# A 32x32 block triangular solve moved from GpSimd to VectorE, in a one-core decoder-layer kernel

### What does this kernel compute?

```
proj = xn @ w_in                                   # q, k, v, z, a, b, ... split by columns
qkv, new_qkv = causal_dwconv(concat(q, k, v), s_qkv, qkv_conv_w); qkv = silu(qkv)
kk = einsum('bhncd,bhnsd->bhncs', k, k)
A = where(strict, beta[..., :, None] * kk * decay, 0.0)
rhs = concatenate([v * beta[..., None], k * (beta * exp(G))[..., None]], axis=-1)
sol = triangular_solve(eye + A, rhs, left_side=True, lower=True)
u, w = sol[..., :Dv], sol[..., Dv:]                # then a scan over the chunks
```

### Which lines change?

The 31 pivots leave GpSimd's program and go to VectorE's, four behind each of the splits of steps 11 to 18 (three in the last), ahead of the evacuation where the step has one. Steps 13 (`qn`) and 15 (`qkt`) keep their work, ahead of the pivots. The used slots of `sol` are handled as two chains, the even and the odd ones, whose instructions alternate; each waits for the one before the last on a semaphore of its own, instead of for the last. In the first four pivots there is one chain. Where VectorE reaches step 11 it waits for `blk`.

```diff
-    def settle(self, eng):
-
-        v = self.base + self.k
+    def settle(self, eng, but=0):
+
+        v = self.base + self.k - but
         eng.wait_ge(self.sem, v if self.it is None else self.it * self.per + v)
...
+        PER_PIECE = 4
+        for n in range(-(-(SB - 1) // PER_PIECE)):
+            b = 11 + n
+            DVE_STEP["cur"][b] = DVE_STEP["cur"].get(b, ()) + (f"solve{n}",)
...
-            def solve(grp):
-
-                pool.wait_ge(g["blk_in"], grp * 64 + 64)
-                pool.sem_inc(pool_passed, 1)
-                mine.inc(pool.tensor_copy(sol[:, :, :], unit[:, :, :]))
-                for j in range(SB - 1):
-                    n, m = SB - 1 - j, j // 4 + 1
-                    mine.settle(pool)
-                    mine.inc(pool.tensor_tensor(prod[:, 0:m, 0:n], blk[:, j, j + 1:SB].unsqueeze(1).to_broadcast([P, m, n]),
-                                                sol[:, 0:m, j:j + 1].to_broadcast([P, m, n]), ALU.mult))
-                    mine.settle(pool)
-                    mine.inc(pool.tensor_tensor(sol[:, 0:m, j + 1:SB], sol[:, 0:m, j + 1:SB], prod[:, 0:m, 0:n], ALU.add))
-                mine.settle(pool)
-                pool.sem_inc(g["solved"], 1)
...
-                solve(grp)
...
+            chain = Count(solve_self)
...
+                elif slot.startswith("solve"):
+                    n0 = int(slot[5:]) * PER_PIECE
+                    if n0 == 0:
+                        dve.wait_ge(g["blk_in"], gr * 64 + 64)
+                        chain.inc(dve.tensor_copy(sol[:, :, :], unit[:, :, :]))
+                    for j in range(n0, min(n0 + PER_PIECE, SB - 1)):
+                        n, m = SB - 1 - j, j // 4 + 1
+                        parts = [slice(r, m, 2) for r in range(min(m, 2))]
+                        for i, hc in enumerate(parts):
+                            k = len(range(m)[hc])
+                            chain.settle(dve, but=1 if len(parts) == 2 and (j > 4 or i) else 0)
+                            chain.inc(dve.tensor_tensor(prod[:, hc, 0:n], blk[:, j, j + 1:SB].unsqueeze(1).to_broadcast([P, k, n]),
+                                                        sol[:, hc, j:j + 1].to_broadcast([P, k, n]), ALU.mult))
+                        for hc in parts:
+                            chain.settle(dve, but=len(parts) - 1)
+                            chain.inc(dve.tensor_tensor(sol[:, hc, j + 1:SB], sol[:, hc, j + 1:SB], prod[:, hc, 0:n], ALU.add))
+                    if n0 + PER_PIECE >= SB - 1:
+                        chain.settle(dve)
+                        dve.sem_inc(g["solved"], 1)
```

More of the change, by code:

```diff
@@ L239, in trunk @@
         act_self, dve_self, pool_self = sem("act_self"), sem("dve_self"), sem("pool_self")
+        solve_self = sem("solve_self")
         pool_passed, dve_passed = sem("pool_passed"), sem("dve_passed")
```

### What did one profiled run look like?

One profiled execution on the slowest core, in us unless ns is written; L12 is line 12 of the kernel. 1 busy time (PEld: TensorE's weight loads), 2 busy tenths in 40 slices (PEclk: granted clock), 3 DMA queues, 4 the chain that ended last, 5 costly groups with the idle time before them and its releaser, 6 DMA issues.

```text
span 2787.2 us, 54613 instructions
## 1 busy us (share of the span) xinstructions
PE 2666.2 (96%) x21133; PEld 2624.0 (94%) x21133; DVE 1656.3 (59%) x2851; ACT 1327.5 (48%) x2010; POOL 452.5 (16%) x845
## 2 busy tenths in 40 slices
PE   6999999999999999999999999999999999999997
PEld 4999999999999999999999999999999999999997
DVE  4747576666757474633345555456766656676664
ACT  4536454454536363433343443344565545665553
POOL 1325161515334251000000000000110000100000
PEclk9999999999999999989999999999999999999998
DMA  5545464545555454766655555746998567985542
GB/s 166 161 135 152 130 181 114 171 136 150 151 150 151 135 160 129 212 174 201 192 157 182 173 166 181 237 137 190 312 309 257 180 195 237 314 276 187 168 160 83
DMA packets 441662, 505.23 MB, mean 181 GB/s; under 512 B 19521, under 2 KB 421690, under 8 KB 438658
## 3 DMA queue, kind: packets, MB, share of 16 engines
q1 hardware_dynamic: 415264, 415.42, 49.2%
q0 software_dynamic: 25664, 87.47, 9.8%
q10 hardware_dynamic: 578, 0.19, 0.0%
HBM read 477.10 MB, written 26.49 MB: 181 GB/s over the span
## 4 chain that ended last, share of the span: by engine, by line
PE 58%; DMA 2%; POOL 1%; ACT 1%; DVE 1%; issue 1%; DVEq 0%; ACTq 0%; SPq 0%; POOLq 0%
PE bank L675 58%; DMA raw<-in_w_o 1%; POOL sol L546 1%; POOL prod L543 1%; ACT xhi L963 0%; DMA raw<-in_w_ffn_down 0%; ACT whi L949 0%; DVE wlo L1236 0%; DVE h L1644 0%; DMA blk<-blk_scratch 0%; DMA raw<-in_w_ple_gate 0%; PE bank L924 0%; DVE xlo L1264 0%; DMA DT<-sol_scratch 0%; DMA sol_scratch<-sol 0%
## 5 line engine op out<-in xcount | busy, mean ns | idle before, releaser
L675 PE MATMUL bank<-xhi,whi 128*128 128x264 f32 x5520 | 1610.7, 292 | 32.6 <-DVE wlo L1236 14.5
L675 PE MATMUL bank<-xlo,whi 128*128 128x264 f32 x5520 | 1585.2, 287 | 0.0
L675 PE MATMUL bank<-xhi,wlo 128*128 128x264 f32 x5520 | 1581.9, 287 | 0.0
L1236 DVE TENSOR_TENSOR wlo<-raw,whi 128x1024 fp32r<-128x1024 f32 x828 | 1012.0, 1229 | 816.8 <-ACT whi L949 815.3
L949 ACT ACTIVATE whi<-raw 128x1024 fp32r<-128x1024 f32 x828 | 872.5, 1058 | 903.4 <-PE bank L675 813.7
L675 PEld LDWEIGHTS bank<-xhi,whi 128*128 128x128 f32 x5520 | 1058.6, 192 | 38.6 <-issue 31.2
L675 PEld LDWEIGHTS bank<-xlo,whi 128*128 128x128 f32 x5520 | 1058.8, 192 | 2.6 <-issue 1.9
L675 PEld LDWEIGHTS bank<-xhi,wlo 128*128 128x128 f32 x5520 | 1056.2, 191 | 0.0
L675 PE MATMUL bank<-ahi,whi 128*128 128x264 f32 x704 | 200.7, 285 | 2.0 <-DVE wlo L1236 2.0
L675 PE MATMUL bank<-ahi,wlo 128*128 128x264 f32 x704 | 200.8, 285 | 0.0
L675 PE MATMUL bank<-alo,whi 128*128 128x264 f32 x704 | 200.4, 285 | 0.0
(11 more groups left out here) (280 smaller groups left out, 1893.8 us busy)
## 6 DMA issues: line engine op xcount, KB each, us to landing
raw<-in_w_in SPq DMA_DIRECT2D x356, 512.0 KB, 3.9
raw<-in_w_ffn_gate SPq DMA_DIRECT2D x88, 512.0 KB, 4.9
raw<-in_w_ffn_up SPq DMA_DIRECT2D x88, 512.0 KB, 4.8
raw<-in_w_ffn_down SPq DMA_DIRECT2D x96, 384.0 KB, 2.9
raw<-in_w_gdn_out SPq DMA_DIRECT2D x64, 512.0 KB, 3.3
chunkS<-in_state_gdn POOLq DMA_DIRECT2D x16, 1024.0 KB, 8.0
raw<-in_w_sconv_out SPq DMA_DIRECT2D x32, 512.0 KB, 3.3
raw<-in_w_o SPq DMA_DIRECT2D x32, 512.0 KB, 3.3
```

The source lines that it names most:

```text
L675: return pe.matmul(out, lhsT, rhs, start=start, stop=stop)
L1236: dve.tensor_tensor(wlo[:, at_ % SPLIT, :, :], raw[:, at_ % RAW, :, :], f32(whi[:, at_ % SPLIT, :, :]), ALU.subtract).then_inc(lo_ready, 1)
```

### How long did it take before?

| | |
|---|---|
| median of 3 runs | 2784.99 us |
| the profiled execution | 2788.91 us, span 2787.2 us |
| TensorE matmuls busy | 2666.2 us (96%), 21133 instructions |
| VectorE busy | 1656.3 us (59%), 2851 instructions |
| ScalarE busy | 1327.5 us (48%) |
| GpSimd busy | 452.5 us (16%), 845 instructions |
| GpSimd `sol` additions (L546), 248 | 127.6 us, 514 ns each |
| GpSimd `prod` products (L543), 248 | 109.6 us, 442 ns each |

### Did it help?

The edit cost 0.54% of the run time.

The changed kernel takes 2805.85 us (median of 8 runs, 2796.94 to 2806.34), the kernel before, beside it, 2790.28 us: a ratio of 1.0054 with a 95% interval of 1.0041 to 1.0068, that is about 15 us slower. One run of the kernel before took 3781.94 us, a third longer than the others, and the ratio leaves it out. In a later comparison it was 2803.86 against 2792.94 us, a ratio of 1.0040 (1.0028 to 1.0051). The profiled executions have spans of 2787.2 us before and 2804.8 us after, 17.6 us apart.

What follows compares the result with a forecast made beforehand. TensorE was taken to bound the stage: held up 7.1 us or a little more and gaining 3.75 us, it loses 3.4 to 4.6 us a group, about 32 us in all, giving 2817 us, range 2790 to 2848 us.

Steps and rivals of the forecast that it cites:

- That TensorE waits 3.75 us a group for the solution, and that the change wins it all: TensorE's stop for the solution, once a group: 30.0 us over eight groups, 3.75 us each, all the change can win.
- That a pivot takes two dependent steps of 0.22 us, since the second chain only fills the first one's latency: Each pivot on VectorE: two dependent small operations of 0.22 us, the second chain hidden in the first's latency, 0.45 us.
- That VectorE is late by 9.6 us where TensorE wants the silu of v1 or the split behind it: VectorE ahead of piece 19's split: pivots 9 us, copy 0.4, wait for blocks 1.1, less 0.9 idle, 9.6 us late.
- The wait for `blk`, put at 1.1 us: VectorE's wait for the blocks ahead of the split of piece 19, from 1005.54 to 1006.67 us in group 7: 1.1 us.
- That 2.5 us of slack leave a hold-up of 7.1 us or a little more: Piece 19's split ends some 2.5 us before TensorE wants it, so 9.6 us of delay holds TensorE up 7.1 us.
- That the delay arrives by the split of piece 19, or the silu of v1: VectorE's delay holds TensorE up at piece 19's split by 7.1 us, or a little more by the silu of v1.
- the net: Per group, TensorE's hold-up by VectorE less the 3.75 us gained: 3.4 to 4.6 us lost, about 32 us in all.

### Why was the prediction right in its direction and twice too large?

The main cause, outright: 31 pivots of 0.41 to 0.48 us each went onto VectorE, which had hardly any idle time between the triangular matrices (step 6) and the convolution of v1 (step 15), and that held TensorE up by 45.5 us in eight groups, where the solve on GpSimd had held it up by 30.0 us. With the pivots left out 42.7 of the 45.5 us went and the kernel took 2753 us, against 2804 to 2806 us with them. With all 31 pivots behind steps 13 to 18 and not 11 to 18, where VectorE never waited for `blk`, TensorE was still held up by 41.6 us.

- **That TensorE waits 3.75 us a group for the solution, and that the change wins it all: right.** The row `DT<-sol_scratch: 30.0, 8` is gone.
- **That a pivot takes two dependent steps of 0.22 us, since the second chain only fills the first one's latency: right.** The copy and 20 pivots ahead of the convolution of v1 took 9.3 us in group 7 (9.4 had been estimated). With a single chain a pivot took only about 0.05 us more, so the alternation, half of the change's idea, bought 0.5 us a group.
- **That VectorE is late by 9.6 us where TensorE wants the silu of v1 or the split behind it: about right, with some luck.** The convolution of v1 ended 7.4 us late in group 7, and 9.2 us late on average over the eight groups. Two terms were mis-sized, and in opposite directions. The wait for `blk`, put at 1.1 us, did not occur in groups 4 and 7 and came to 17.7 us in the other six, 2.2 us a group. And the durations of VectorE's present work were taken from a trace in which GpSimd was solving beside it. With GpSimd idle that work took 0.84 us less in group 7: 9.27 of copy and pivots, less 0.92 of former idle time, 0.07 of an earlier start and 0.84 gives 7.44 us. About 0.7 of the 0.84 us are shorter operations; the rest is that neighbouring operations overlap by their ends where idle time stood between them before. When GpSimd was kept as busy as before beside the changed kernel, the time grew by some 40 us. Most of that is the pivots themselves: the copy and 20 pivots took 13.1 us in group 7 and not 9.3, which makes some 30 us in eight groups, an estimate from this one group.
- **That 2.5 us of slack leave a hold-up of 7.1 us or a little more: the step that missed.** TensorE's waits came to 45.5 / 8 = 5.7 us a group, 3.5 us less than the delay (2.2 to 4.8 us less, by group; 7.4 and 4.4 us in group 7). TensorE's clock, which the sum left out, explains part of it: between the stall for `EG` (what step 13, `qn`, computes) and the transposes that want the silu of v1 its matmuls ran at the lower clock in six of the eight groups, 1.6 us lost on average, and a slower TensorE uses up delay without waiting. That leaves 1.9 us of slack. With the pivots behind steps 13 to 18, where no stall stood ahead of the silu, 6.8 us of delay became 5.2 us of waiting, a slack of 1.6 us.
- **That the delay arrives by the split of piece 19, or the silu of v1: half right.** It never came by the split. 33.8 us came at `qn` behind piece 14, which the prediction had not named, and 11.7 us at the silu. The sum of the waits depended on it little: with the pivots moved behind `qn` the wait there vanished and the one for the silu rose to 41.6 us.

So by the waits the net was 5.7 - 3.75 = 1.9 us a group and not 3.4 to 4.6: 15 us in all and not 32. Where a small difference is taken between two large terms, a third too much in one of them (4 + 3.75 = 7.75 us for 5.7) doubles the result.

That the two engines get in each other's way is seen best on GpSimd in the kernel before. Its products ranged from 211 to 1372 ns, and the long ones lie beside VectorE's splits. One that started 0.10 us behind a split took 1.26 us and ended 0.13 us after it; the next took 0.38 us, and one beside VectorE's evacuation out of a bank 0.30 us. The Trainium skill, page "SBUF — State Buffer", section "SBUF: two separate sides", says that VectorE and GpSimd share one pair of ports, and that when a VectorE operation has two SBUF inputs and GpSimd's reads SBUF, whichever starts first holds the pair for its whole instruction and the other waits. For the splits, which have two SBUF inputs, the traces agree:

```profile
L543 POOL TENSOR_TENSOR prod<-blk,sol x248: 211/305/1372, 116.0 to 1041.5; 128x60 f32<-128x60 f32 x12, 128x54 f32<-128x54 f32 x8, 128x66 f32<-128x66 f32 x8, 128x28 f32<-128x28 f32 x8
...
1012.19 1.23 DVE L1236 TENSOR_TENSOR wlo<-raw,whi 128x1024 fp32r<-128x1024 f32 x1 [0.50 <-ACT whi L949]
...
1012.29 1.26 POOL L543 TENSOR_TENSOR prod<-blk,sol 128x52 f32<-128x52 f32 x1
...
1014.32 0.38 POOL L543 TENSOR_TENSOR prod<-blk,sol 128x50 f32<-128x50 f32 x1
...
1020.02 0.30 POOL L543 TENSOR_TENSOR prod<-blk,sol 128x60 f32<-128x60 f32 x1
```

What stays open: why the kernel before took 2773 us in the comparison that held the kernel without pivots and 2790 to 2793 us in the others. No profile of it was taken there, and the changed kernel did not run in that one. So against the kernel before on the same chip, leaving out the pivots gained 20 us, where TensorE's waits fell by 27.5 us, and the main cause rests on TensorE's waits. Kernels that ran in that comparison with all 31 pivots, in other places, took 2801 and 2808 us, 48 and 55 us more than the one without.

### What carries over to other kernels?

Before work is moved to a free engine's neighbour, look at the idle time of that neighbour in the very stretch between the step that feeds the work and the next thing the bottleneck wants from it, not at its share of the span: VectorE was 59% busy, and had 0.9 us free in the 20 us that mattered. In the three places that were tried, moving the work only changed the name of the wait (33.8 + 11.7 us, 41.6 us, or 45.3 us more for the splits). And take into account that the engine which is relieved stops slowing the one beside it: durations from the old trace are too long, here by about 0.7 us in 20. Last, look at more than one turn of a loop: the group that was used to look closely showed no wait for `blk`, and six of the eight had one.

### What did the hardware show that was not expected?

**Short operations of GpSimd slow short ones of VectorE badly.** A pair of VectorE's interleaved operations, the larger of 33 to 46 elements, took 0.23 us from start to start alone, and mostly 0.33 to 0.40 us while GpSimd ran products and additions of the same kind. GpSimd's own took 0.30 to 0.35 us beside them, hardly more than the 0.30 us beside VectorE's evacuations. Over the run the additions' busy time rose from 67.7 to 83.0 us, while the splits of 1024 elements stayed at 1.22 to 1.23 us.

**TensorE's stalls can cost more than their length.** Behind some of its stalls TensorE's granted clock is 0.50, its lower level of 1.2 GHz, for some microseconds. In group 6 of the changed kernel it stood still for `EG` until 908.16 us, and its matmuls then ran at the lower level (window, us, busy of each engine with instructions, granted clock, DMA share, GB/s):

```profile
904.00:906.00 2.00, 0.00 (x0) 0.00 (x0) 2.00 (x16) 1.57 (x2) 0.00 (x0) 1.00 0.41 75
906.00:908.00 2.00, 0.00 (x0) 0.00 (x0) 1.97 (x4) 0.00 (x0) 0.00 (x0) 0.77 0.68 196
908.00:910.00 2.00, 1.84 (x9) 1.84 (x9) 2.00 (x18) 0.00 (x0) 0.00 (x0) 0.50 0.78 252
910.00:912.00 2.00, 2.00 (x11) 2.00 (x10) 2.00 (x10) 0.00 (x0) 0.00 (x0) 0.50 0.00 2
914.00:916.00 2.00, 2.00 (x18) 2.00 (x18) 2.00 (x9) 1.03 (x1) 0.00 (x0) 1.00 0.43 89
```

Summed over the eight groups (one minus the granted clock, times the time, from 100 to 1120 us of the profile) this is 17.0 us without the pivots, 25.6 before the change, 30.7 after it (25.6 in a second profile of the same kernel), and 52.9 with GpSimd kept busy. So 9 to 14 us of the time between the kernel without pivots and the changed one go with the clock, and at most 5 us of the change's own 15 us. The sum of the stalls does not set it: with the pivots behind steps 13 to 18, where one stall of 4.9 to 5.8 us stands in each group, it is 39.2 us; with eight pivots behind each of steps 16 to 19, where three stalls of 3.7 us or less come to 5.6 us a group, it is 22.2 us. Part of it overlaps the stalls themselves, and the account is rough. Set against the kernel without pivots, all stalls and the clock together come within 3 us of the spans of the kernel before and of the changed one, though these ran on other chips, and miss those of other kernels by up to 12 us.
